# Low parts of the weights stored in the ring buffers, and ring refills released by the end of a product

### Which function is being tuned?

```python
z = rmsnorm(x, norm1_w) @ w_in                  # -> attention, mLSTM
x = x + mixed @ w_out
q = rmsnorm(x, norm2_w) @ peer_w_q              # picks experts and gates
y = sum over chosen experts of gelu(u[e] . x) * gate * v[e]
x = rmsnorm(x + y, final_norm_w)
p = rmsnorm_2(x, mix_norm_w) @ w_in_2           # -> delta rule, RWKV-7
h = x + concat(o_dn, o_rw) @ w_out_2
h = h + memory_cross_attention(...)
h = h + square(relu(rmsnorm_2(h, ffn_norm_w) @ ffn_w1)) @ ffn_w2
out = rmsnorm_2(h, final_norm_w_2)
```

### Which lines change?

The low parts get four buffers in place of two, at the addresses of the four ring buffers: the subtraction of slot n reads the raw slot in `ring[s]` and writes its result over it. A ring buffer is therefore refilled when the product that reads the low part has ended (`used`), where it was refilled when the subtraction had ended (`split_low`). The high parts keep their two buffers and their wait.

```diff
-        WL = [sb(f"w_low{i}", AR0 + 12288 + 2048 * i, 2048, F22) for i in range(2)]
+        WL = [sb(f"w_low{i}", 4096 + 2048 * i, 2048, F22) for i in range(4)]
...
-                        sp.wait_ge(ev["split_low"], n - 3)
+                        sp.wait_ge(used, n - 3)
...
-                        sp.wait_ge(ev["split_low"], n + s - 3)
+                        sp.wait_ge(used, n + s - 3)
...
-                v.tensor_tensor(WL[s % 2][:, 0:w], flat(ring[s])[:, 0:w], WH[s % 2][:, 0:w].bitcast(F32),
+                v.tensor_tensor(WL[s][:, 0:w], flat(ring[s])[:, 0:w], WH[s % 2][:, 0:w].bitcast(F32),
                                 ALU.subtract).then_inc(ev["split_low"], 1)
...
-            return [w[s % 2][:, :].rearrange("p (k n) -> p k n", k=4) for w in (WH, WL)]
+            return [w[:, :].rearrange("p (k n) -> p k n", k=4) for w in (WH[s % 2], WL[s])]
```

More of the change, by code:

```diff
@@ L2354, in stage2_pe @@
             for s in range(4):
-                w = [x[s % 2][:, 0:4 * 272].rearrange("p (k n) -> p k n", k=4) for x in (WH, WL)]
+                w = [x[:, 0:4 * 272].rearrange("p (k n) -> p k n", k=4) for x in (WH[s % 2], WL[s])]
                 pe.wait_ge(ev["split_low"], SLOT0["small"] + s + 1)
```

### What did one profiled run look like?

The page is one execution under the profiler, slowest core; times in us unless marked ns, Lnnn a source line. Parts: engine busy times, 40 slices in busy tenths (PEclk is TensorE's granted clock), DMA queues, the critical chain, the costliest instruction groups (busy, mean ns, idle before and its releaser), DMA issues.

```text
span 4135.6 us, 54917 instructions
## 1 busy us (share of the span) xinstructions
PE 3749.9 (91%) x22490; PEld 3340.0 (81%) x22490; DVE 2460.1 (59%) x2666; ACT 1492.3 (36%) x1254; POOL 141.4 (3%) x164
## 2 busy tenths in 40 slices
PE   8996899999999999999999997739486979999998
PEld 8985799999888888888889895729285867888887
DVE  3545548977677766666666444563644445656656
ACT  3333333355433334334343332121212433333333
POOL 1000000000000000000000000202020000000000
PEclk8998999999999999999999997868687989999999
DMA  4551445566677755655645450000003524555554
GB/s 167 173 193 40 164 163 180 182 219 223 254 239 243 255 198 201 202 200 199 203 162 182 156 183 31 4 7 0 0 0 132 182 102 156 191 190 186 192 188 147
DMA packets 122887, 650.34 MB, mean 157 GB/s; under 512 B 10736, under 2 KB 43888, under 8 KB 49552
## 3 DMA queue, kind: packets, MB, share of 16 engines
q1 hardware_dynamic: 116224, 620.20, 43.3%
q0 software_dynamic: 6544, 28.44, 1.9%
HBM read 620.81 MB, written 27.79 MB: 157 GB/s over the span
## 4 chain that ended last, share of the span: by engine, by line
PE 86%; DVE 10%; ACT 2%; issue 1%; DMA 0%; DVEq 0%; ACTq 0%; SPq 0%; PEldq 0%
PE pairs L2176 19%; PE pairs L2177 18%; PE pairs L2178 18%; PE quad L2221 11%; PE quad L2222 6%; PE quad L2332 2%; DVE w_low L1923 2%; PE pairs L2334 2%; PE quad L2324 1%; PE quad L2262 1%; PE quad L2651 1%; DVE arena L1838 0%; ACT w_high L1045 0%; PE quad L2518 0%; PE quad L2567 0%
## 5 line engine op out<-in xcount | busy, mean ns | idle before, releaser
L1923 DVE TENSOR_TENSOR w_low<-ring,w_high 128x2048 fp32r<-128x2048 f32 (+1 forms) x556 | 1268.9, 2284 | 962.9 <-ACT w_high L1045 962.3
L1045 ACT CAST w_high<-ring 128x2048 fp32r<-128x2048 f32 (+1 forms) x556 | 1056.4, 1901 | 1796.2 <-PE pairs L2178 1322.7
L2176 PE MATMUL pairs<-x_t,w_high 128*128 128x256 f32 x2592 | 745.1, 287 | 21.9 <-DVE w_low L1923 14.1
L2177 PE MATMUL pairs<-x_t,w_high 128*128 128x256 f32 x2592 | 738.4, 285 | 0.0
L2178 PE MATMUL pairs<-x_t,w_low 128*128 128x256 f32 x2592 | 738.3, 285 | 0.0
L2221 PE MATMUL quad<-x_t,w_high 128*128 128x512 f32 x1984 | 705.4, 400 | 13.6 <-DVE w_low L1923 13.6
L2176 PE MATMUL pairs<-w_high,act_high 128*128 128x512 f32 x1568 | 612.9, 391 | 10.2 <-DVE w_low L1923 6.5
L2177 PE MATMUL pairs<-w_low,act_high 128*128 128x512 f32 x1568 | 612.1, 390 | 0.0
L2178 PE MATMUL pairs<-w_high,act_low 128*128 128x512 f32 x1568 | 611.7, 390 | 0.0
L2222 PE MATMUL quad<-x_t,w_low 128*128 128x256 f32 x1984 | 558.7, 282 | 0.0
L2176 PEld LDWEIGHTS pairs<-x_t,w_high 128*128 128x128 f32 x2592 | 502.9, 194 | 24.8 <-DVE w_low L1923 16.8
(11 more groups left out here) (502 smaller groups left out, 3450.9 us busy)
## 6 DMA issues: line engine op xcount, KB each, us to landing
ring<-pu SPq DMA_DIRECT2D x128, 1024.0 KB, 4.9
ring<-pv SPq DMA_DIRECT2D x128, 1024.0 KB, 4.9
ring<-f SPq DMA_DIRECT2D x128, 1024.0 KB, 4.7
ring<-win SPq DMA_DIRECT2D x48, 1024.0 KB, 4.9
ring<-dn SPq DMA_DIRECT2D x32, 1024.0 KB, 4.9
ring<-rw SPq DMA_DIRECT2D x24, 1024.0 KB, 4.7
ring<-wout SPq DMA_DIRECT2D x16, 1024.0 KB, 4.8
ring<-wq SPq DMA_DIRECT2D x16, 1024.0 KB, 4.9
```

The lines of the kernel that those rows point to most:

```text
L1045: nc.scalar.copy(WH[s % 2][:, 0:w], flat(ring[s])[:, 0:w]).then_inc(ev["split_high"], 1)
L1923: v.tensor_tensor(WL[s % 2][:, 0:w], flat(ring[s])[:, 0:w], WH[s % 2][:, 0:w].bitcast(F32), ALU.subtract).then_inc(ev["split_low"], 1)
L2176: mm(out, stat[0], mov[0], start=start, stop=False, skip_group_check=True)
L2177: mm(out, stat[0], mov[1], start=False, stop=False, skip_group_check=True)
```

### What were the times without the change?

| what | value |
|---|---|
| median of three runs | 4138.13 us |
| the profiled execution's own time | 4137.72 us |
| its span in the trace | 4135.6 us |
| TensorE matmul busy | 3749.9 us (91% of the span) |
| TensorE weight load busy (overlaps) | 3340.0 us (81%) |
| VectorE busy | 2460.1 us (59%) |
| ScalarE busy | 1492.3 us (36%) |
| DMA, mean over the span | 157 GB/s |
| chain of waits | PE 86%, DVE 10%, ACT 2% of the span |
| mean granted TensorE clock | 0.939 of full speed |

### What was expected?

The prediction took TensorE to bound the streamed stages, with slack in the cast and subtraction that feed it. Its sum was 4138 + 0 us: 4138 us, range 4129 to 4149, with chance 0.80 of staying within 0.2%.

### What happened to the run time?

Change in run time: +0.76%.

The changed kernel takes 4170.12 us (median of 4 runs, 4169.92 to 4170.55) against 4138.16 us (4 runs) before: 1.0076 of the time before, 95% interval 1.0063 to 1.0090, 32.0 us slower. The profiled execution spans 4168.0 us. Its mean granted TensorE clock is 0.939, as before.

The account below looks back on a forecast made before the run.

Parts of the forecast that it names:

- the refills themselves stay in time: Ring refills: loaded at product end, a load lands 4.9 us after issue, leaving about 14 us of slack; no time added.
- the length of a product, and so the slack: Streamed stages: shortest product about 9.4 us, usual one about 13.7 us; about 14 us of refill slack remain where some 28 were.
- the store of spilled gates and the gate loads share the queue, but each lasts less than the slack: Queue shared with the refills: gate stores and loads each last less than the slack of about 14 us; no time added.
- The sum: Whole kernel: 4138 + 0 us, so the change adds no time.
- strongest rival: Low-part passes (738.3 and 612.1 us) stretched 1% by DMA filling buffers beside them: about 4152 us; slower overall had chance 0.12.
- in-place subtraction costs nothing by itself: Subtraction step: done in place it has the same form and length, 2.28 us; no time added.

### Why was the prediction wrong?

The prediction was no change, 4138 us; the kernel became 32.0 us slower (4170.12 us), by two causes of similar size. The prediction had put both at nothing. The first, 13.6 us, is that in the stage that runs second-layer expert products alone, the loads of the spilled gates (the factors of the chosen experts, parked in DRAM) stand in SyncE's queue behind the four refills of a block of four slots; refills that wait for the end of a product push them back, VectorE waits for them (39.8 us in 15 waits after, 0.9 us in one before), its next subtraction is late, and TensorE stands still once in each block. With the gate loads queued ahead of the refills, the changed kernel took 4156.52 us instead of 4170.12. The second, 18.4 us (4156.52 less the 4138.08 us of the kernel before beside it), is that the matmuls run at another pace when the low parts lie in the ring: 5.60 us instead of 5.44 us for a second-layer product of 24 matmuls, at the same fully granted clock. Moving the arena (which holds the high parts and the activations) by 32 bytes against the ring, with nothing else changed, took that kernel from 4156.52 to 4137.15 us; the product then took 5.49 us, and the rest of the time came back from products with loaded weights, which are quicker than before.

- *Right: the refills themselves stay in time.* With the refill at the end of the product and the gate loads moved ahead, and the low parts left where they were, the kernel took 4137.52 us (0.9989 to 1.0008 of before). The later refill costs nothing once the gate loads do not queue behind it.
- *Wrong: the length of a product, and so the slack.* The prediction multiplied the mean duration of a matmul's row, 390 ns or 285 ns, by the count and got 9.4 and 13.7 us for a product, and 14 us of slack. Rows of matmuls overlap. In the second layer they start 227 ns apart, so a product of 24 lasts 5.44 us; a product of 48 with the weights loaded lasts 5.76 us. Two products less the 4.9 us of a load leave about 6 us. That was still enough for the refills. The Trainium skill, in "Perfetto Trace Analysis", section "Identifying the Most-Contended Engine", states that matmul busy share is a poor measure of how close a kernel is to its roofline, because matmuls are pipelined. This trace shows the overlap, with rows of 390 ns that start 227 ns apart.
- *Wrong, and the step that failed: "the store of spilled gates and the gate loads share the queue, but each lasts less than the slack".* It set the duration of a gate load against the slack of a refill, which it had at 14 us. With the true slack of about 6 us the load, 6.2 us, doesn't pass even that test. What counts is when the load is issued and when its own reader needs it. Before, 10.1 us lay between the two and the load took 6.2, so 3.9 us were spare. After, the issue comes 3.6 us ahead of its reader, 6.5 us less, and the reader waits about 2.7 us (39.8 us in 15 waits). The late refills without the in-place low parts cost 17.7 us (4155.8 against 4138.08 us). Within the whole change the same cause is worth 13.6 us; so the two causes don't simply add: alone they are 17.7 and 18.4 us, together 32.0. TensorE's waits in the stage were 14.3 us with the late refills alone and 9.7 us in the whole change; that the slower products cover part of the delay fits this, but no run tests it.
- *Right that TensorE could slow down, wrong about why.* The sum had no term for it. As its strongest rival the prediction named matmuls that read the low parts "beside buffers that a DMA is filling", and gave 1%, about 4152 us, a small chance. The pace did change, by 2.9% in the second-layer products, but not by the refills: late refills with the low parts in the arena leave it at 5.440 us, and with the low parts in the ring the matmuls keep one pace (697 to 703 ns for three) with the DMA share at 1.02 and at 0.00. And the change has two signs: products of 48 matmuls that load the weights became quicker, 5.760 to 5.653 us, which gave back part of the loss. The Trainium skill, in "SBUF — State Buffer", section "Who interferes with whom", states that a DMA never contends with a compute engine; these stretches, with 697 to 703 ns at either share, and the runs with the moved refill, with 5.440 us, agree.
- *Right: in-place subtraction costs nothing by itself*, 2284 ns before and 2283 ns after.

Shown is that the distance between ring and arena changes the pace of these matmuls. By which rule stays open: with the arena 32 bytes up a second-layer product took 5.493 us, with 64 bytes 5.573 us, and the kernel 4142.8 us. It is also not the only thing that sets the pace: with the low parts in the ring and nothing moved, such products took 5.60 us in one stage and 5.55 us in another, and those of an earlier stage took 5.60 us in the changed kernel and 5.55 us once loads further on stood in another order. What chooses between the two is not shown. Of the products with loaded weights, those of 48 matmuls took 5.653 or 5.654 us wherever the arena lay; the first-layer ones of 32 matmuls took 5.65 us as before, 5.62 with the arena 32 bytes up and 5.55 with 64. No run separates what gives these gains.

### What carries over to other kernels?

When the wait of one transfer is made later, look at what stands behind it in the same issuing queue: each of those transfers has its own reader and its own slack, measured from issue to first use. Take the length of a product from the distance between the starts of matmuls, not from the duration of their rows. When a buffer is moved in SBUF, compare the pace of the matmuls before and after at the same granted clock, and try a move of a few words before giving the design up.

### What did the runs show of the hardware that was not expected?

The place of a moving or loaded operand in SBUF changes the pace of float32r matmuls at the full granted clock: in one and the same stage 24 matmuls of 512 columns took 5.440, 5.493, 5.573 or 5.600 us, depending on where the low parts lay and on how far the arena lay from the ring. With the low parts in the ring and no address changed, such matmuls also ran at two paces, 5.55 and 5.60 us for 24, in one kernel. With the low parts as the loaded operand, 48 matmuls of 256 columns took 5.760 us with all operands in the arena and 5.653 us with the low parts in the ring. With all operands in the arena, a move of the arena by 32 bytes changed nothing (5.440 us and 4138.06 us).
